# Ten raw weight buffers and five buffers of high parts, with panels split four ahead

**Trace summary.** One profiled execution on the slowest core, in us unless ns is written; L12 is line 12 of the kernel. 1 busy time (PEld: TensorE's weight loads), 2 busy tenths in 40 slices (PEclk: granted clock), 3 DMA queues, 4 the chain that ended last, 5 costly groups with the idle time before them and its releaser, 6 DMA issues.

```text
span 995.7 us, 11543 instructions; the slowest of 8 cores (982.0 to 995.7 us)
## 1 busy us (share of the span) xinstructions
PE 860.1 (86%) x4343; PEld 502.0 (50%) x4343; DVE 643.7 (65%) x754; ACT 486.3 (49%) x593; POOL 49.6 (5%) x55
## 2 busy tenths in 40 slices
PE   0677778999999888998879899999989999989986
PEld 0133446878776633535346455545544555545543
DVE  5334434676777246344378688878777888877875
ACT  2112123412131166335266477767666677676764
POOL 4000000000000030100014000000000000000000
PEclk9868889999999988998989899999999999999998
DMA  8999999999999896897899999999999999999994
GB/s 285 325 332 330 333 289 304 283 314 310 292 329 282 275 283 221 245 277 232 250 300 345 297 333 334 337 328 328 331 334 329 339 327 340 328 320 312 341 332 145
DMA packets 86450, 302.96 MB, mean 304 GB/s; under 512 B 9922, under 2 KB 12255, under 8 KB 86190
## 3 DMA queue, kind: packets, MB, share of 16 engines
q1 hardware_dynamic: 84650, 297.41, 92.7%
q0 software_dynamic: 1456, 4.57, 1.8%
q10 hardware_dynamic: 288, 0.23, 0.1%
HBM read 300.31 MB, written 1.93 MB: 304 GB/s over the span
## 4 chain that ended last, share of the span: by engine, by line
PE 49%; DMA 33%; DVE 9%; ACT 4%; issue 3%; SPq 1%; ACTq 0%; DVEq 0%
DMA RW<-in_weights 33%; PE PB L1337 13%; PE PB L1338 12%; PE PB L1339 12%; PE PB L1262 4%; ACT WH L618 3%; DVE WL L891 3%; DVE AD L912 2%; PE PB L1300 1%; SPq L519 1%; DVE WX L891 1%; PE PB L1534 1%; PE PB L1387 1%; DVE X L1110 1%; PE PB L1395 1%
## 5 line engine op out<-in xcount | busy, mean ns | idle before, releaser
L618 ACT ACTIVATE WH<-RW 128x1024 fp32r<-128x1024 f32 (+2 forms) x376 | 385.4, 1032 | 304.7 <-DMA RW<-in_weights 294.6
L891 DVE TENSOR_TENSOR WL<-RW,WH 128x1024 fp32r<-128x1024 f32 (+1 forms) x338 | 411.5, 1229 | 155.6 <-ACT WH L618 151.7
L1337 PE MATMUL PB<-WH,H2H 128*68 128x512 f32 x352 | 142.9, 406 | 13.3 <-DVE WL L891 12.6
L1338 PE MATMUL PB<-WH,H2L 128*68 128x512 f32 x352 | 139.0, 395 | 0.0
L1339 PE MATMUL PB<-WL,H2H 128*68 128x512 f32 x352 | 139.0, 395 | 0.0
L1262 PE MATMUL PB<-RW,CS 128*32 128x512 f32 x640 | 99.6, 704 | 44.7 <-DMA RW<-in_weights 44.7
L1337 PE MATMUL PB<-WH,HH 128*128 128x388 f32 (+1 forms) x272 | 96.3, 354 | 0.1
L1338 PE MATMUL PB<-WH,HL 128*128 128x388 f32 (+1 forms) x272 | 93.8, 345 | 0.0
L1339 PE MATMUL PB<-WX,HH 128*128 128x388 f32 x256 | 88.1, 344 | 0.0
L1337 PEld LDWEIGHTS PB<-WH,H2H 128*68 128x68 f32 x352 | 48.7, 138 | 71.7 <-DVE WL L891 46.2
L1337 PE MATMUL PB<-WH,AH 128*68 128x512 f32 x176 | 71.1, 404 | 12.1 <-DVE WL L891 11.9
(11 more groups left out here) (242 smaller groups left out, 806.4 us busy)
## 6 DMA issues: line engine op xcount, KB each, us to landing
RW<-in_weights SPq DMA_DIRECT2D x520, 512.0 KB, 9.6
RW<-in_weights SPq DMA_DIRECT2D x32, 388.0 KB, 9.5
RW<-in_weights SPq DMA_DIRECT2D x16, 384.0 KB, 7.5
XP<-in_x_t SPq DMA_DIRECT2D x4, 896.0 KB, 12.4
XO<-in_x_own_t SPq DMA_DIRECT2D x1, 664.0 KB, 4.7
G<-in_b_g SPq DMA_DIRECT2D x1, 512.0 KB
SS<-in_gla_state POOLq DMA_DIRECT2D x1, 512.0 KB, 9.2
G<-in_b_g POOLq DMA_DIRECT2D x1, 512.0 KB, 12.1
```

The costliest lines, as they stand in the source:

```text
L618: a.activation(WH[s % HIS][:, 0:w], RW[n % RAW][:, 0:w], ACT.Copy).then_inc(S["w_hi"], 1)
L891: d.tensor_tensor(low(n)[:, 0:w], RW[n % RAW][:, 0:w], WH[s % HIS][:, 0:w].bitcast(F32), ALU.subtract)\
L1337: e.matmul(out, h[:, k, cols], wh, start=first, stop=False)
L1338: e.matmul(out, l[:, k, cols], wh, start=False, stop=False)
```

**Timings so far.**

| what | value |
|---|---|
| time, median of 3 runs | 995.64 us |
| time of the profiled execution | 997.57 us |
| span of its slowest core (core 7) | 995.7 us |
| spans of all cores | 982.0 to 995.7 us |
| TensorE matmuls busy | 860.1 us, 86% |
| VectorE, ScalarE busy | 643.7 us, 486.3 us |
| DMA | 302.96 MB, mean 304 GB/s |
| loads of 512 KB, issue to landing (median) | 9.6 us |

**Task.**

```python
mod = jnp.dot(jax.nn.silu(c), w_ada[l]) + b_ada[l]
sh1, sc1, g1, sh2, sc2, g2 = jnp.split(mod[:, None, :], N_MOD, axis=-1)
h = rmsnorm(x, g_mix[l]) * (1 + sc1) + sh1
z = jnp.dot(h, w_in[l])
...   # z is split: window attention o_a, pooling o_b, gated linear attention o_c
mix = jnp.concatenate([o_a, o_b, o_c], axis=-1).astype(x.dtype)
x = x + g1 * jnp.dot(mix, w_out[l])
h2 = rmsnorm(x, g_ffn[l]) * (1 + sc2) + sh2
gate, up = jnp.split(jnp.dot(h2, w_gu[l]), 2, axis=-1)
x = x + g2 * jnp.dot(jax.nn.silu(gate) * up, w_down[l])
y = rmsnorm(x, g_final)
```

**Patch.** Three constants change: one raw buffer more, one buffer of high parts less, and the lead of the split one panel shorter. A buffer of either kind has 4 KB per partition.

```diff
-RAW, HIS, AHEAD = 9, 6, 5
+RAW, HIS, AHEAD = 10, 5, 4
```

**Forecast.** Weight stream binds from 700 to 800 us; from 325 to 500 us the full ring waits while TensorE works through side steps. 995.6 - 3.1 (ring) + 1.2 (shorter lead) = 993.7 us, range 989.0 to 998.0.

**After the run.** Run time went down by 0.85%.

The changed kernel took 986.0 us (median of 17 runs, 984.66 at best), the kernel before 996.1 us (17 runs beside them). The ratio, taken over the runs and not from the two medians, is 0.9915, 95% interval 0.9891 to 0.9939: 0.85% faster, about 8.5 us. The medians lie 10.1 us apart. (A few runs of either kernel had half of the chip at a lower clock; ratios here leave those out.)

The account below looks back on a forecast made before the run.

Parts of the forecast that it names:

- a deeper ring of raw buffers gives nothing where the stream is saturated: From 700 to 800 us, DMA share 1.00 at 335 GB/s: the queue is never empty, so panels only wait longer.
- the stream runs one panel further into each stall: From 325 to 500 us: one panel time, 1.56 us, per stall after which the chain falls back on a DMA piece.
- two returns to a DMA piece: Behind the idle stretch, 325 to 500 us: returns at 428.97 and 491.32 us, so the ring saves about 3.1 us.
- the shorter lead costs about 1.2 us: Between 320 and 600 us: about one of TensorE's 8 waits for low parts grows by 1.24 us, about 1.2 us back.
- The strongest way to the other side: Between 320 and 600 us: most of 8 low-part waits grow by 1.24 us, 10 us less 3, ending near 1002 us.

**Why the prediction was right about the main cause, and wrong about its size and about the lead.**

The forecast was 993.7 us, with a range of 989.0 to 998.0; the kernel took 986.0 us. The main cause of the gain is the tenth raw buffer, at work in the middle of the kernel (attention, linear attention, output projection), where TensorE is busy with side steps (scores, states, turned rows), the nine raw buffers stand full and the next load has to wait. With the tenth buffer alone (six buffers of high parts and a lead of five kept) the ratio to the kernel before was 0.9918, against 0.9915 for the whole change. With ten buffers allowed only in that middle stretch, from gq, its first block, to gate0, the first block of the feed-forward part, it was 0.9909.

The parts are measured below on the median core: the median span of a run's eight cores, averaged over runs. The lead is the number of panels by which a weight panel is split into its high and low part ahead of its turn; it is five before and four in the changed kernel.

- **The step that a deeper ring of raw buffers gives nothing where the stream is saturated** held. With the tenth buffer allowed only from gate0 on, the ratio was 0.9968, that of the changed kernel with nine raw buffers (0.9967). From gate0's first load to the last the changed kernel needed 415.9 us and the kernel before 416.2 us; between 700 and 800 us the stream moved 334 and 335 GB/s. The extra load in flight only waited longer: a median of 11.7 us from issue to landing in place of 10.1 us.
- **The step that the stream runs one panel further into each stall, for up to 1.56 us** held as far as the place and the direction go. With a lead of five in both, the tenth buffer took 6.8 us from the median core (992.8 to 986.0 us). With the memory and the lead of the changed kernel, ten buffers in the middle took 4.8 us (987.7 to 982.9 us). Between 325 and 500 us 46.59 MB passed in the changed kernel and 45.14 MB before, as means over the eight cores. That one stall gains at most one panel time was not measured.
- **The step that the chain of waits shows two returns to a DMA piece, so that the ring saves 2 x 1.56 = 3.1 us,** failed: the ring saved 6.8 us. Two was the number of long DMA pieces in one core's chain of waits behind the idle stretch, and that is not the number of times that the queue ran low. In the 40 slices of the DMA view from 325 to 500 us, core 7 of the kernel before falls to 5 tenths or less in six places. Only the dips near 421 and 482 us are followed by a DMA piece in the chain; for the other four it holds none, as from 365.6 to 429.0 us and from 438.6 to 491.3 us it stays with the compute engines. Counted by loads over the whole kernel, without its start, the kernel before has 7.0 stalls per core (mean over eight cores, six on core 7) in which a load is issued with at most one other still in flight, loads within three of each other taken as one stall. The 6.8 us divided by the 7.0 stalls are about 1.0 us each; so the number was less than a third of what it was, and the price per stall, if all count alike, some way too high. This division is a reading and no measurement of a stall. Nor do fewer stalls go with a shorter time: the same count is 5.25 with the tenth buffer alone and in the changed kernel, and 5.6 and 5.5 in the two kernels in which only the lead works (nine raw buffers, or ten only from gate0 on), which gained 2.1 us. That a late panel hidden behind a side step still sets back the loads of the saturated stage is an argument that fits these numbers and was not isolated.
- **The step that the shorter lead costs about 1.2 us** failed too, in its sign, as far as the runs tell: some 2 to 3 us were gained. With lead and high parts changed and nine raw buffers the ratio was 0.9967 (0.9933 to 1.0000), and with ten only from gate0 on, again in effect the lead, 0.9968 (0.9946 to 0.9989); the median core fell by 2.1 us in both. TensorE's waits for low parts between 320 and 600 us, from which the cost was worked out, were 10.0 us in 9 waits, not more than the 13.4 us in 8 before. Why the lead gains was not isolated. That ScalarE and VectorE reach read-outs and side steps with one panel less to wait for is an argument and not shown, and the lead of four was not tried apart from the five buffers of high parts.
- **The strongest way to the other side, near 1002 us,** came from the same waits, and nothing of it appeared.

The two misses are of like size: 3.7 us on the ring (3.1 forecast, 6.8 measured) and 3.3 us on the lead (1.2 lost in the forecast, 2.1 gained). Either alone would have left the sum near 990 us, inside the range.

Together: the tenth buffer alone 6.8 us and the lead alone 2.1 us on the median core of one chip make 8.9; the whole change, on another chip, measured 7.7 us (989.8 to 982.1). The time is that of the slowest core and fell a little more, since the slowest core stands less far above the median one: 3.1 us (changed kernel) against 5.4 us (before) on that chip. What makes the cores differ was not looked into. Whether a part of the gain lies ahead of the middle stretch is not shown: ten buffers in the middle alone give 4.8 of the 5.6 us that ten throughout give over ten only from gate0 on.

The Trainium skill, "Perfetto Trace Analysis", section "Optimization Strategy", says that a gap which repeats on the unit that ought to be saturated can mean that there are too few buffers. The trace and the runs agree: six dips before, and a faster kernel with one buffer more. The same page, section "Identifying the Most-Contended Engine", advises to judge DMA by HBM utilization, that is by what it moves, and not by occupancy. The trace agrees: between 325 and 500 us, core 7 of the kernel before had a DMA share of 0.85 at 254 GB/s, and core 3 a share of 0.81 at 262 GB/s.

**What to carry to other kernels.**

Where a stream is saturated in its last stage, panels that arrive earlier there shorten the whole: on one chip the first load of the last, saturated stage landed 4.7 us earlier with the tenth buffer alone than with the shorter lead alone (one profiled execution of each), and the median core was 4.7 us shorter. So look for what a ring buffer is worth in all stalls of the stages before, on all cores, as dips of the queue in a finely sliced DMA view or as loads issued into a nearly empty queue, and not in the DMA pieces of one core's chain: four of six dips left none there. The count is a first estimate and no price list. At the 1.0 us per stall that the tenth buffer suggests, an eleventh should have given about 5 us for the 5.25 stalls that were left; its ratio, 0.9874 against 0.9893 and 0.9915 with ten, leaves 2 to 4 us, with intervals that overlap. A buffer taken from a pool that is not short can pay for it: five buffers of high parts in place of six, together with the shorter lead, cost nothing that the runs show (0.9967). And constants that move together have to be run apart before any of them gets a price.

**What the runs showed of the hardware.**

With all eight cores reading weights in loads of 512 KB, the stream of the slowest core stood at 330 to 335 GB/s between 600 and 800 us with nine or ten raw buffers, while the time from issue to landing between 700 and 800 us rose from 10.1 to 11.7 us: more loads in flight bought waiting, not rate. The spread between cores that do the same work was 13.7 us in the profiled execution before (982.0 to 995.7 us) and 8.9 us after (973.9 to 982.8 us), as large as the gain itself, so a difference of this size needs the median core as well as the slowest.
